# A two-layer diffusion backbone on eight cores: the fourth panel's first two groups side by side, tile 3's rows held behind a rounding, the second tile's transposes inside the second pool group

## The chip, the cores and the metric

One Trainium2 chip, one program on its 8 cores; each core computes its own 256 of the 2048 latent tokens, and no core speaks to another. The metric is the device time of the slowest core in microseconds, the median of several executions. Each core has TensorE (PE, matmuls), VectorE (DVE), ScalarE (ACT), GpSimd (POOL) and SyncE (SP), which here only issues DMAs.

## The reference

Two layers over `x` (2048 x 1024, f32), with a context prefix `ctx` (256 x 1024). Only what bears on the change is kept here:

```python
def reference(x, c, ctx, c_ctx, ada_w, ada_b, norm_w, hgrn_w_in, ...):
    # layer 0: gated recurrence over the tokens, in both directions
    shift, scale, gate = _adaln(c, ada_w[0], ada_b[0])          # silu(c) @ w + b, in three parts
    hx = rmsnorm(x, norm_w[0]) * (1.0 + scale) + shift
    s_f, s_b = hgrn2_final_states(hc, hgrn_w_in[0], lbs[0])     # the context's last states
    x = x + gate * hgrn2_mixer(hx, hgrn_w_in[0], lbs[0], gnorm_w, hgrn_w_out[0], s_f, s_b)
    # layer 1: pooling mixer
    hx = rmsnorm(x, norm_w[1]) * (1.0 + scale) + shift
    x = x + gate * pool_mixer(hx, rows, GRID_W, pool_w_in[0], pool_w_grp[0], pool_scale[0], pool_w_out[0])
    return rmsnorm(x, final_norm_w)

def _hgrn2_gates(h, w_in, lb):
    f_f, f_b, i = jnp.split(h @ w_in[:, :3 * W], 3, axis=-1)
    f = lb[d] + (1.0 - lb[d]) * jax.nn.sigmoid(f_pre)           # per direction d
    # keys 1 - f, decays log(f), values i

def gla_final_state(k, v, log_f, s0):
    # per chunk: b = cumsum(log_f), k_end = k * exp(b_last - b), u = k_end^T v; s = exp(b_last) * s + u

def pool_mixer(h, ...):
    u, z = jnp.split(h @ w_in, 2, axis=-1)
    # centred means of u by groups, minus u, times w_grp, times silu(z), @ w_out
```

## The kernel before, in words

**Exactness.** Products are kept near f32 by splitting both operands: a part rounded to fp32r (`h_hi`, `w_hi`), the remainder of the tokens in fp32r (`h_lo`), the remainder of the weights in bf16 (`w_lo`), with the tokens in bf16 (`h_bf`). A *group* is one tile of 128 tokens times one *panel* of 1024 x 512 weights: 16 *high* matmuls (`h_hi` and `h_lo` by `w_hi`, 8 slices k, L1668 and L1669), then 8 *low* ones (`h_bf` by `w_lo`, L1680), into one bank of PSUM.

**Panels come in pieces.** A panel has 4 pieces q of 512 KB (two slices each). SyncE loads a piece into one of a few raw buffers (`load_piece`; a buffer is free when the remainder of its last piece is cut), ScalarE rounds it to `w_hi` (`cut_round`, L736, counts `hi_done`), and VectorE (`cut_rest`, L1133, counts `lo_dve`) or GpSimd (L626, L628) cuts the remainder to `w_lo`.

**Tiles of tokens.** A core walks 18 tiles: those of 7 other blocks, nearest first, two of the context, two of its own (`slot` is the block, `o` the tile in it). For tile n >= 2: `load_natural` (rows as they lie, `xnat`) and `load_turned` (transposed, `xt`) on SyncE; `chunk_stats` on ScalarE (squares, root; L705 to L708); `chunk_diag` on VectorE (root times identity, L1093); `spread_rstd` on TensorE (L1706); `chunk_norm` on VectorE (L1099); `chunk_mod` on ScalarE (L719); `split_chunk` on VectorE (`h_hi` L1111, `h_lo` L1114) and `chunk_bf` on ScalarE (L728).

**Order of the work.** `GROUPS` lists all groups; a loop over t in each engine's program walks them, and each engine's order is written out by hand. Kind F is a gate (a *unit* u), kind V a value. Groups 0 to 5 are the *opening*: three panels (2, 0, 1) against tiles 0 and 1, side by side, piece by piece, as the condition's weights (`ada`) and pieces arrive; functions `open_high(g, q)` and `open_low(g, q)` do one piece of one group. From group 6 (`NOPEN`) on, groups go one after the other through `wide_group`. Groups 6 and 7 are unit 2 and unit 3: tiles 0 and 1 by the fourth panel (`OPEN` = 3). Groups 8 and 9 are tile 2's values, 10 and 11 tile 3's, 12 to 15 the gates of slot 1, which bring panels 4 and 5.

**A unit's chain.** VectorE clamps the group's bank (`unit_clamp`, L1275), ScalarE takes exponential and logarithm (`unit_exp` L812, `unit_log` L819), VectorE multiplies by the bound (L1281 for units 0 and 1, L1349 later), ScalarE `unit_bound` (L824), VectorE subtracts and rounds to `lf_hi` (L1290, L1369), GpSimd cuts `lf_lo` (L637), TensorE sums the decays over the tile (`decay_sums(u, "own")` and for the first tile of a slot `"rest"`, L1840 and L1841), VectorE takes keys (L1307), ScalarE their exponential (`key_exp`, L806), TensorE the product with the values (`state_parts`, L1858), VectorE adds the state (L1382, L1383). The carry from tile to tile is one row (`carry_over`, L1252 to L1264). These steps are placed by tick, the group's index plus a fixed distance; TensorE does those due in tick t between the high and the low matmuls of group t (`between=earlier_units`):

```python
OWN_TICK = {u: tick_of(g) + 2 for u, g in enumerate(UNITS)}
REST_TICK = {u: tick_of(g) + 3 for u, g in enumerate(UNITS) if has_rest(u)}
```

In order of time around the first part of the change, TensorE did: opening; group 6 high, own sum of unit 0, group 6 low; group 7 high, rest of unit 0, own of unit 1, state of unit 0, spread for tile 3, group 7 low; group 8 high, own of unit 2, state of unit 1, low; group 9 high, rest of unit 2, own of unit 3, state of unit 2, low; group 10 high, state of unit 3, spread for tile 4, low.

**Pool layer.** `x1` is the residual after layer 0. For each tile p: squares and root on ScalarE (`row_rms`), scaled halves on VectorE (L1545) and ScalarE (L985), 8 transposes on TensorE (`turn_residual(p)`, L2024), modulation on both (L1552, L992), split on VectorE (`second_tokens`, L1560 and L1561). Groups PU + 0 and + 1 are tile 0 by panels 22 and 23, PU + 2 and + 3 tile 1 by the same. Group PU + 2 waits for tile 1's split by halves (`h1_half`). GpSimd cuts panel 23's remainders.

## Time and profile before

| | |
|---|---|
| three runs | 741.23, 741.35, 764.29 us; median 741.35 |
| the profiled execution | 747.72 us |
| its span on core 3, the slowest | 745.9 us, granted clock 0.990 |
| spans of cores 0 to 7 | 737.3, 732.8, 735.4, 745.9, 743.5, 733.7, 731.6, 735.6 us |
| busy, core 3 | TensorE 711.5 us (95%), VectorE 500.4 (67%), ScalarE 430.0 (58%), GpSimd 333.4 (45%) |
| high matmuls L1668, L1669 | 560 each, 418 and 393 ns mean |

The profile is of one execution, read on its slowest core; times in rows are microseconds from the start of that core's span. In a timeline a row is start, duration, engine, line, operation, output <- inputs, shape and count; in brackets the idle time of the engine ahead of it and what ended it. A matmul's duration is longer than the distance to the next, as they overlap; the work is read from start to start. The granted clock is the share of full speed (2.4 GHz) that TensorE had. PEld is TensorE's weight load, beside its matmuls.

### The profile page before, as it was taken

What the parts mean: (1) busy time and instruction counts of PE and PEld (TensorE: products, weight loads), DVE (VectorE), ACT (ScalarE), POOL (GpSimd) and SP (SyncE); (2) the same over time, 40 slices, a digit from 0 to 9 for tenths busy, and PEclk for the clock granted to TensorE, in tenths of its full rate; (3) what the DMA queues carried; (4) which work ended last, traced back from release to release, by engine and by line L of the source; (5) the groups of instructions that cost most, each with busy time, mean ns of one, the idle gap of its engine ahead of it and who ended that gap; (6) DMA issues with size and microseconds to landing.
All of it is one profiled execution on the core that took longest, in us unless ns stands there. A gap on an engine that the chain in (4) does not pass through costs nothing. (4 is left out here: it accounts for less than half of the span.)

```text
span 745.9 us, 11045 instructions; the slowest of 8 cores (731.6 to 745.9 us)
## 1 busy us (share of the span) xinstructions
PE 711.5 (95%) x4028; PEld 528.2 (71%) x4028; DVE 500.4 (67%) x815; ACT 430.0 (58%) x829; POOL 333.4 (45%) x256
## 2 busy tenths in 40 slices
PE   4889799999999999999999999999989999989996
PEld 2445476777777777776777667768989988667975
DVE  2546697796876869769779642844667777582345
ACT  2424777366575553444444546437698878575653
POOL 0000448177193102002002175266978887669940
PEclk9989899999999999999999999999999999999999
DMA  8999717236061552562642234025644444486601
GB/s 209 236 248 285 248 39 248 78 118 203 30 194 60 177 194 90 189 198 85 194 145 85 85 103 123 2 84 177 198 117 143 138 142 138 147 240 189 207 1 56
DMA packets 37477, 108.96 MB, mean 146 GB/s; under 512 B 3504, under 2 KB 12976, under 8 KB 37424
## 3 DMA queue, kind: packets, MB, share of 16 engines
q1 hardware_dynamic: 37424, 108.26, 47.7%
q8 instruction: 32, 0.52, 0.3%
q14 instruction: 21, 0.17, 0.1%
HBM read 107.20 MB, written 1.05 MB: 145 GB/s over the span
## 5 line engine op out<-in xcount | busy, mean ns | idle before, releaser
L1668 PE MATMUL bank<-w_hi,h_hi 128*128 128x512 f32 x560 | 234.0, 418 | 2.3 <-ACT w_hi L736 1.8
L1669 PE MATMUL bank<-w_hi,h_lo 128*128 128x512 f32 x560 | 220.1, 393 | 0.0
L637 POOL TENSOR_TENSOR lf_lo<-e_t,lf_hi 128x512 bf16<-128x512 f32 x36 | 52.7, 1465 | 256.2 <-DVE lf_hi L1369 249.5
L626 POOL TENSOR_TENSOR w_lo<-raw,w_hi 128x512 bf16<-128x512 f32 x83 | 111.6, 1344 | 110.8 <-ACT w_hi L736 99.3
L1680 PE MATMUL bank<-w_lo,h_bf 128*128 128x512 bf16 x560 | 133.4, 380 | 2.0 <-DVE w_lo L1133 1.9
L736 ACT ACTIVATE w_hi<-raw 128x1024 fp32r<-128x1024 f32 x92 | 94.8, 1050 | 60.6 <-DMA raw<-w_pan 60.6
L1668 PEld LDWEIGHTS bank<-w_hi,h_hi 128*128 128x128 f32 x560 | 106.2, 190 | 31.4 <-ACT w_hi L736 2.7
L1669 PEld LDWEIGHTS bank<-w_hi,h_lo 128*128 128x128 f32 x560 | 106.1, 190 | 22.8 <-issue 0.7
L628 POOL TENSOR_TENSOR w_lo<-raw,w_hi 128x512 bf16<-128x512 f32 x83 | 116.7, 1406 | 0.0
L1680 PEld LDWEIGHTS bank<-w_lo,h_bf 128*128 128x128 bf16 x560 | 52.9, 98 | 60.0 <-issue 6.6
L1690 PE MATMUL bank<-h_hi,w_hi 128*128 128x256 f32 x320 | 82.4, 296 | 1.4 <-DVE zs L1452 1.4
L1691 PE MATMUL bank<-h_lo,w_hi 128*128 128x256 f32 x320 | 78.0, 282 | 0.0
L1690 PEld LDWEIGHTS bank<-h_hi,w_hi 128*128 128x128 f32 x320 | 60.8, 190 | 3.7 <-DVE zs L1452 2.2
L806 ACT ACTIVATE k_til<-k_til 128x512 f32<-128x512 f32 x36 | 22.6, 628 | 69.0 <-DVE k_til L1307 69.0
L1691 PEld LDWEIGHTS bank<-h_lo,w_hi 128*128 128x128 f32 x320 | 61.0, 190 | 0.3 <-issue 0.2
L719 ACT ACTIVATE xt<-xt,gadd,gmul 128x128 f32<-128x128 f32 x128 | 50.9, 483 | 7.5 <-DVE xt L1099 7.5
L1235 DVE SCALAR_TENSOR_TENSOR acc<-raw,sil,acc 128x1024 f32<-128x1024 f32 x28 | 41.7, 1488 | 18.4 <-DMA raw<-ada_late 17.8
L812 ACT ACTIVATE e_t<-g_t 128x512 f32<-128x512 f32 x36 | 22.8, 633 | 43.7 <-DVE g_t L1275 43.7
L1694 PE MATMUL bank<-h_bf,w_lo 128*128 128x256 bf16 x320 | 41.9, 274 | 0.0
L824 ACT ACTIVATE e_t<-e_t 128x512 f32<-128x512 f32 x36 | 22.7, 632 | 31.4 <-DVE e_t L1349 29.7
L1858 PEld LDWEIGHTS bank<-v_sb,k_til 128*128 128x128 f32 x288 | 37.6, 192 | 3.5 <-issue 1.3
L1858 PE MATMUL bank<-v_sb,k_til 128*128 128x128 f32 x288 | 38.2, 275 | 0.2 <-ACT v_sb L861 0.2
(241 smaller groups left out, 1218.1 us busy)
## 6 DMA issues: line engine op xcount, KB each, us to landing
raw<-w_pan SPq DMA_DIRECT2D x92, 512.0 KB, 4.8
raw<-ada_late SPq DMA_DIRECT2D x36, 512.0 KB, 4.5
acc<-w_pan SPq DMA_DIRECT2D x20, 512.0 KB, 5.7
xt<-x_turn SPq DMA_DIRECT2D x18, 512.0 KB, 4.6
ada_ring<-ada SPq DMA_DIRECT2D x16, 512.0 KB, 14.3
xnat<-x_nat SPq DMA_DIRECT2D x16, 512.0 KB, 4.7
x<-x_nat SPq DMA_DIRECT2D x2, 512.0 KB, 6.1
wg<-w_grp SPq DMA_DIRECT2D x1, 1024.0 KB, 8.4
```

The costliest lines, as they stand in the source:

```text
L626: pool.tensor_tensor(w_lo[:, b, 2 * q, :], raw(i)[:, 0:HALF], w_hi[:, b, 2 * q, :].bitcast(FP32), ALU.subtract)
L628: pool.tensor_tensor(w_lo[:, b, 2 * q + 1, :], raw(i)[:, HALF:2 * HALF], w_hi[:, b, 2 * q + 1, :].bitcast(FP32), ALU.subtract).then_inc(s[ ...
L637: pool.tensor_tensor(lf_lo[:, u % 2, :], e_t[:, u % 2, :], lf_hi[:, u % 2, :].bitcast(FP32), ALU.subtract).then_inc(s["f_lo"], 1)
L719: ins = act.activation(xt[:, n % 2, k, :], xt[:, n % 2, k, :], ACT.Identity, scale=gmul[:, row, k:k + 1], bias=gadd[:, row, k:k + 1])
L736: act.activation(w_hi[:, PANEL_BUF[n], 2 * q:2 * q + 2, :], raw(i).rearrange("p (k n) -> p k n", n=HALF), ACT.Copy).then_inc(s["hi_done"], 1)
L1668: pe.matmul(dst, hi[:, k, c], w_hi[:, b, k, :], start=(k == 0), stop=False)
L1669: pe.matmul(dst, lo[:, k, c], w_hi[:, b, k, :], start=False, stop=False)
L1680: ins = pe.matmul(dst, bf[:, k, c], w_lo[:, b, k, :], start=False, stop=(k == KT - 1))
L1690: pe.matmul(dst, w_hi[:, b, k, c], h_hi[:, k, :], start=(k == 0), stop=False)
L1691: pe.matmul(dst, w_hi[:, b, k, c], h_lo[:, k, :], start=False, stop=False)
L1694: ins = pe.matmul(dst, w_lo[:, b, k, c], h_bf[:, k, :], start=False, stop=(k == KT - 1))
L1858: ins = pe.matmul(bank[U0 + half][:, c], k_til[:, u % 2, c], v_sb[:, tile, half * HALF + j * P:half * HALF + (j + 1) * P], start=(first an ...
```

## The change

**TensorE.** Groups 6 and 7 leave the loop. Their high matmuls go piece by piece, both groups on one piece before the next; then the own sum of unit 0, the low matmuls of 6 and of 7, the rest of unit 0, the own sum of unit 1, the state of unit 0. The loop begins at group 8. The spread for tile 2 goes from ahead of group 4's last piece to behind it; that for tile 3 goes from group 7 to group 8. `turn_residual(1)` goes from behind group PU + 0 to the middle of PU + 1's high matmuls.

**SyncE.** Tile 2's natural rows come behind all pieces of the opening, and tile 3's wait for the rounding of the fourth panel's third piece.

**ScalarE.** Tile 2's squares go behind the rounding of the fourth panel's piece 0, its modulation is done in two halves about unit 1's bound, tile 3's squares go behind unit 2's logarithm in tick 6. The one-row copies of the triangle (`tri_b`, `tri_r`) come from VectorE. In the pool layer three roundings of panel 23 come behind tile 0, one behind tile 1's rows, instead of two and two.

**VectorE.** Tile 2's diagonal comes behind the opening's last remainder and its norm behind the clamps of units 0 and 1; the third and fourth remainders of the fourth panel are cut behind unit 0 and inside unit 1, instead of inside unit 1 and behind it; tile 2 is split whole ahead of unit 2's multiply; tile 3's diagonal comes at the end of tick 6 and its norm in tick 7.

```diff
--- before.py
+++ after.py
@@ -440,11 +440,11 @@
-            return {0: [2], 7: [3]}.get(t, []) if t < 8 else chunk_jobs(t, 2)
+            return chunk_jobs(t, 2) if t >= 8 else []
...
-            return {7: [3]}.get(t, []) if t < 8 else chunk_jobs(t, 2)
+            return [3] if t == 8 else chunk_jobs(t, 2) if t > 8 else []
@@ -555,12 +555,12 @@
                     sp.dma_start(tri_in[:, :, :], consts[:, 1:5, :]).then_inc(s["const_in"], 16)
-                if q == 2:
-                    load_natural(2)
+            load_natural(2)
             load_piece(PIECE_OF["w", OPEN, 0])
...
                 load_piece(PIECE_OF["w", OPEN, q])
+            sp.wait_ge(s["hi_done"], w_index(OPEN, 2) + 1)
             load_natural(3)
@@ -711,14 +711,15 @@
-            def chunk_mod(n):
+            def chunk_mod(n, ks=range(KT)):
...
                 act.wait_ge(s["xs_done"], n + 1)
-                for k in range(KT):
+                for k in ks:
                     ins = act.activation(xt[:, n % 2, k, :], xt[:, n % 2, k, :], ACT.Identity,
                                          scale=gmul[:, row, k:k + 1], bias=gadd[:, row, k:k + 1])
-                ins.then_inc(s["mod_done"], 1)
+                if KT - 1 in ks:
+                    ins.then_inc(s["mod_done"], 1)
@@ -793,8 +794,6 @@
                 cut_round(OPEN_PANEL[0], q)
-                if q == NQ - 1:
-                    chunk_stats(2)
                 cut_round(OPEN_PANEL[1], q)
@@ -824,6 +823,7 @@
             cut_round(OPEN, 0)
+            chunk_stats(2)
             cut_round(OPEN, 1)
@@ -832,9 +832,9 @@
             unit_log(1)
+            chunk_mod(2, range(KT // 2))
             unit_bound(1)
-            chunk_mod(2)
-            chunk_stats(3)
+            chunk_mod(2, range(KT // 2, KT))
@@ -843,10 +843,16 @@
                         key_exp(k_u)
+                    if k_u == 3:
+                        act.activation(tri_b[0:1, 0, :], ones[0:1, :], ACT.Copy).then_inc(s["tri_done"], 1)
+                        act.activation(tri_r[0:1, 0, :], ones[0:1, :], ACT.Copy).then_inc(s["tri_done"], 1)
                 if kind == "F":
...
                     unit_log(u)
+                    if t == NOPEN:
+                        chunk_stats(3)
                 else:
@@ -985,8 +991,7 @@
                 if p == 1:
-                    for q in range(2, 4):
-                        cut_round(PANEL_PU + 1, q)
+                    cut_round(PANEL_PU + 1, 3)
                 act.wait_ge(s["x1_tr"], 2 * p + 2)
@@ -996,7 +1001,7 @@
                 if p == 0:
-                    for q in range(2):
+                    for q in range(3):
                         cut_round(PANEL_PU + 1, q)
@@ -1197,8 +1202,6 @@
                 cut_rest(OPEN_PANEL[1], q)
-                if q == NQ - 1:
-                    chunk_diag(2)
                 if q == 2:
@@ -1281,7 +1284,7 @@
                 if u == 1:
-                    cut_rest(OPEN, 2)
+                    cut_rest(OPEN, 3)
                 dve.wait_ge(s["f_l2"], u + 1)
@@ -1289,12 +1292,13 @@
-            chunk_norm(2)
+            chunk_diag(2)
             unit_clamp(0)
             unit_clamp(1)
+            chunk_norm(2)
             first_unit(0)
+            cut_rest(OPEN, 2)
             first_unit(1)
-            cut_rest(OPEN, 3)
@@ -1308,10 +1312,6 @@
                         carry_over(k_u)
-                    if k_u == 3:
-                        step(dve.tensor_copy(tri_r[0:1, 0, :], ones[0:1, :]))
-                        dve.tensor_copy(tri_b[0:1, 0, :], ones[0:1, :]).then_inc(s["tri_done"], 1)
                 for n in chunk_jobs(t, 1):
@@ -1323,8 +1323,6 @@
                         chunk_diag(n + 1)
-                if t == 4:
-                    chunk_diag(3)
                 for late in pieces[ahead:]:
@@ -1341,13 +1339,17 @@
                         carry_over(k_u)
-                    for n in chunk_split(t):
+                    splits = chunk_split(t) if t > NOPEN else []
+                    for n in splits:
                         split_chunk(n, ("hi",))
...
                         late_piece(late)
+                    if t == NOPEN:
+                        split_chunk(2)
+                    if t == NOPEN + 1:
+                        chunk_norm(3)
                     dve.wait_ge(s["f_l1"], u + 1)
                     dve.tensor_tensor(e, e, bound_row(slot)[:, c], ALU.mult).then_inc(s["f_m"], 1)
-                    splits = chunk_split(t)
                     for n in splits:
@@ -1369,6 +1371,8 @@
                         dve.tensor_tensor(g, g, l, ALU.add).then_inc(s["f_g"], 1)
+                    if t == NOPEN:
+                        chunk_diag(3)
                 for before in (u for u in units_at(U_TICK, t) if GROUPS[UNITS[u]][2] == 1):
@@ -1653,7 +1657,7 @@
-            def wide_group(g, dst, parts, tile, ks=range(KT), ready=None, between=None, halves=None, bf_count=0):
+            def wide_group(g, dst, parts, tile, ks=range(KT), ready=None, between=None, halves=None, bf_count=0, midway=None):
@@ -1667,6 +1671,8 @@
                     pe.matmul(dst, lo[:, k, c], w_hi[:, b, k, :], start=False, stop=False)
+                    if midway and k == KT // 2 - 1:
+                        midway()
                 if between:
@@ -1813,11 +1819,11 @@
                     turn_cond(q + 1)
-                else:
+                open_high(4, q)
+                open_low(4, q)
+                if q == NQ - 1:
                     pe.wait_ge(s["mod_ready"], NQ)
                     spread_rstd(2)
-                open_high(4, q)
-                open_low(4, q)
                 open_high(5, q)
@@ -1836,7 +1842,7 @@
                     if slot == 1:
-                        pe.wait_ge(s["tri_done"], 2)
+                        pe.wait_ge(s["tri_done"], 3)
                 pe.matmul(x, tri_r[:, m, :], lf_hi[:, u % 2, :], start=first, stop=False, skip_group_check=True)
@@ -1869,7 +1875,24 @@
-            for t in range(NOPEN, G_HEAD):
+            bank_free(pe, NOPEN)
+            open_high(NOPEN, 0)
+            bank_free(pe, NOPEN + 1)
+            open_high(NOPEN + 1, 0)
+            for q in range(1, NQ):
+                open_high(NOPEN, q)
+                open_high(NOPEN + 1, q)
+            pe.wait_ge(s["tri_done"], 1)
+            decay_sums(0, "own")
+            for q in range(NQ):
+                open_low(NOPEN, q)
+            for q in range(NQ):
+                open_low(NOPEN + 1, q)
+            decay_sums(0, "rest")
+            decay_sums(1, "own")
+            state_parts(0)
+            for t in range(NOPEN + 2, G_HEAD):
                 kind, slot, o, half, _ = GROUPS[t]
@@ -1879,8 +1902,6 @@
-                    if t == 6:
-                        pe.wait_ge(s["tri_done"], 1)
                     for u in units_at(REST_TICK, t):
@@ -2030,9 +2051,8 @@
                 wide_group(G_PU + i, bank[OUT_BANK[i]][:, :], tokens, i // 2,
-                           halves=("h1_half", "h1_done") if i % 2 == 0 else None)
-                if i == 0:
-                    turn_residual(1)
+                           halves=("h1_half", "h1_done") if i % 2 == 0 else None,
+                           midway=(lambda: turn_residual(1)) if i == 1 else None)
```

## Rows read from the trace of the kernel before

**Rows 1.** windows, core 3: groups 6-7, slow stretch, 8-9, 10 (last four: clock, DMA)

```profile
76.86:97.76 20.90, 17.15 (x66) 10.97 (x65) 14.72 (x23) 15.59 (x30) 7.57 (x5) 0.84 0.61 213
82.08:91.70 9.62, 7.70 (x21) 4.57 (x22) 7.78 (x12) 8.05 (x19) 3.47 (x2) 0.68 0.49 146
97.76:111.70 13.94, 13.94 (x72) 10.13 (x71) 12.54 (x18) 11.83 (x23) 7.03 (x6) 1.00 0.05 17
111.70:119.39 7.69, 6.76 (x36) 5.06 (x35) 7.04 (x7) 5.28 (x9) 7.69 (x7) 1.00 0.98 335
```

**Rows 2.** timeline of TensorE, core 3, groups 6 to 9: start, duration, what, idle before

```profile
79.23 0.50 PE L1668 MATMUL bank<-w_hi,h_hi 128*128 128x512 f32 x1 [0.18 <-ACT w_hi L736]
...
82.08 0.80 PE L1668 MATMUL bank<-w_hi,h_hi 128*128 128x512 f32 x1 [1.66 <-ACT w_hi L736]
...
88.49 0.85 PE L1680 MATMUL bank<-w_lo,h_bf 128*128 128x512 bf16 x2 [1.91 <-DVE w_lo L1133]
...
97.76 0.58 PE L1668 MATMUL bank<-w_hi,h_hi 128*128 128x512 f32 x1
...
101.62 0.40 PE L1840 MATMUL bank<-lf_hi,tri_r 128*128 128x512 f32 x1
...
102.08 1.05 PE L1858 MATMUL bank<-v_sb,k_til 128*128 128x128 f32 x8
102.97 1.89 PE L1680 MATMUL bank<-w_lo,h_bf 128*128 128x512 bf16 x8
104.51 0.58 PE L1668 MATMUL bank<-w_hi,h_hi 128*128 128x512 f32 x1
```

**Rows 3.** timeline of TensorE, core 3, group 10 and the start of 11

```profile
115.55 1.05 PE L1858 MATMUL bank<-v_sb,k_til 128*128 128x128 f32 x8
117.53 0.49 PE L1706 MATMUL bank<-diag,ones 128*128 128x128 f32 x2 [0.93 <-DVE diag L1093]
...
119.39 0.58 PE L1668 MATMUL bank<-w_hi,h_hi 128*128 128x512 f32 x1
```

**Rows 4.** timeline of ScalarE, core 3, end of the opening to group 9

```profile
68.05 1.04 ACT L705 ACTIVATE xnat<-xnat 128x1024 f32<-128x1024 f32 x1
...
72.44 1.06 ACT L736 ACTIVATE w_hi<-raw 128x1024 fp32r<-128x1024 f32 x1 [0.81 <-DMA raw<-w_pan]
...
78.12 1.06 ACT L736 ACTIVATE w_hi<-acc 128x1024 fp32r<-128x1024 f32 x1 [0.84 <-DMA acc<-w_pan]
...
80.99 1.04 ACT L736 ACTIVATE w_hi<-acc 128x1024 fp32r<-128x1024 f32 x1
...
101.80 3.17 ACT L719 ACTIVATE xt<-xt,gadd,gmul 128x128 f32<-128x128 f32 x8
...
106.78 0.61 ACT L806 ACTIVATE k_til<-k_til 128x512 f32<-128x512 f32 x1
```

**Rows 5.** timeline of VectorE, core 3, the same stretch and group 10

```profile
72.06 1.22 DVE L1133 TENSOR_TENSOR w_lo<-acc,w_hi 128x1024 bf16<-128x1024 f32 x1
...
82.85 1.33 DVE L1281 TENSOR_TENSOR e_t<-e_t,lbv 128x512 f32<-128x512 f32 x1 [0.58 <-ACT l_t L819]
...
106.09 2.29 DVE L1114 TENSOR_TENSOR h_lo<-xt,h_hi 128x1024 fp32r<-128x1024 f32 x1
...
113.64 1.31 DVE L1313 CAST tri_r<-ones 1x128 fp32r<-1x128 f32 x1
```

**Rows 6.** timeline of GpSimd, core 3, unit 1's remainder

```profile
87.38 2.19 POOL L637 TENSOR_TENSOR lf_lo<-e_t,lf_hi 128x512 bf16<-128x512 f32 x1 [3.75 <-DVE lf_hi L1290]
```

**Rows 7.** timeline of TensorE, core 3, second tile's transposes and third pool group

```profile
667.62 1.09 PE L2024 MATMUL bank<-ident,xn 128*128 128x128 f32 x8 [1.76 <-DVE xn L1545]
...
674.06 0.58 PE L1668 MATMUL bank<-w_hi,h_hi 128*128 128x512 f32 x1
```

**Rows 8.** timeline of VectorE, core 3, second tile's last low half

```profile
674.07 1.66 DVE L1561 TENSOR_TENSOR h_lo<-hf,h_hi 128x512 fp32r<-128x512 f32 x1
```

**Rows 9.** timeline of GpSimd, core 3, last remainder of the second pool panel

```profile
672.02 1.73 POOL L628 TENSOR_TENSOR w_lo<-raw,w_hi 128x512 bf16<-128x512 f32 x1
```

## The prediction

> **What bounds the kernel now.** I read the busy shares first, then TensorE's busy time by stretch, then its timeline where the diff touches it, then the other engines' beside it. TensorE is busy 95% of the span (the table above), so its waits, its slow stretches and its own work count, and another engine only where TensorE waits for it. The fourth panel's first two groups (6 and 7) hold TensorE from 76.86 to 97.76: 20.90 us with 17.15 busy, at a granted clock of 0.84 [rows 1]. The reader is to see three waits there, 0.18 and 1.66 us for ScalarE's roundings of the panel's last pieces and 1.91 us for VectorE's remainder of the fourth [rows 2]; and a stretch from 82.08 to 91.70 at a mean clock of 0.68, in part 1.2 GHz and not 2.4 [rows 1]. Group 10 has one more wait, 0.93 us, for tile 4's diagonal [rows 3]. In the pool layer the second tile's transposes wait 1.76 us [rows 7].
>
> **The change, part by part.** TensorE's prices from start to start at full clock [rows 2]: a group's 16 high matmuls 97.76 to 101.62, 3.86 us; a pair of decay sums 0.46; four state products 0.89; 8 low matmuls 102.97 to 104.51, 1.54. Spreading a root over the partitions is 0.3: the diagonal's start to the group's end, 117.53 to 119.39 [rows 3], less 1.54. In the chains below a step over half a panel takes ScalarE 0.6 us (106.78 [rows 4]), VectorE 0.6 to 0.7, half of its 1.22 for a whole one (72.06 [rows 5]), and GpSimd 1.3 alone.
>
> *Opening.* Tile 2's squares and root, 1.6 us from 68.05, move behind the rounding of the fourth panel's piece 0 [rows 4]. The opening's last two roundings and remainders come earlier (the remainder of 72.06 [rows 5] at about 71.1), and the transfers of pieces 2 and 3, issued as those buffers come free, by 0.7 and 1.0 us. Piece 0 is rounded at 73.5 [rows 4], so tile 2's diagonal is ready at 73.5 + 1.6 + 0.3 = 75.4. TensorE now asks for it one group later, at 74.07 + 1.34 = 75.4. I take 0; if it is late it costs 1.6 at most, the whole of the squares. Tile 2's rows now come behind three pieces and have until 73.5: nothing. SyncE's hold of tile 3's rows until the third rounding (now 78.4) also holds panel 4's first pieces, queued behind, by about 2 us; ScalarE rounds these after 101: nothing. If that cover went, 2 us.
>
> *Groups 6 and 7 side by side.* A rounded piece now feeds 8 matmuls, 1.93 us, so from 76.9 the pieces are wanted at 76.9, 78.8, 80.7 and 82.6. The third and fourth were rounded at 79.1 and 82.0 [rows 4] and come 0.7 earlier: no wait. The high parts end at 84.6, a decay sum at 85.0, and the low parts want the third and fourth remainders at 86.0 and 86.4. VectorE: unit 0 rounded 81.5, third remainder 82.7, unit 1's multiply 1.33 (its long form beside GpSimd [rows 5]) 84.0, sum 84.6, fourth remainder 85.8. No wait. Lows end at 88.1, two decay sums and unit 0's state products at 90.0; its keys are there (VectorE 87.8, ScalarE 88.4), and GpSimd has unit 1's remainder at 88.5. Group 8 needs tile 2 split: VectorE clamps to 88.4 and splits (0.68, 1.14) to 90.2; ScalarE's two halves of the modulation end at 85.7. So **group 8 starts at 90.2, not 97.76: 7.6 less**, of which 3.75 are the waits, 0.3 the spread that moves on, and the rest clock.
>
> *What is late next.* ScalarE: exponential and log of unit 2 89.6, tile 3's squares and root 91.2, bound 91.8; VectorE rounds 92.9, GpSimd 94.2; TensorE asks at 94.1. Then keys of unit 1 93.8, clamp 94.4, carry rows 96.0, norm of tile 3 (its spread ends 96.0) 97.2, multiply 97.8, bound 98.4, rounding 99.9, GpSimd 101.2, asked for at 101.9. ScalarE modulates tile 3 (3.17 [rows 4]) to 101.6, rounds two pieces of panel 4 to 103.5, and only then does unit 2's key exponential, 104.0. TensorE is there at 102.1: **a new wait of 1.9 us** in group 9, where there is none now [rows 1]. Tile 3's split, its low half in the long form of 2.29 [rows 5], is done at 104.9. Group 10 starts at 106.5 and asks for its diagonal at 111.2, where I have it at 111.2. The two one-row copies (113.64 and the next, 2.5 us [rows 5]) have left the queue ahead of it; on ScalarE they are under half a microsecond and nobody queues on them. Group 11 starts at 113.0, not 119.39 [rows 3]: **6.4 us less**. TensorE's own work from 76.86 is 5 x 5.40 + 6 x 0.46 + 4 x 0.89 + 2 x 0.3 = 33.9 of the 42.53, so no more than 8.6 can go. Behind it other engines have had their slack, and the lead carries to the end.
>
> The long forms deserve a look. VectorE's multiply at 82.85 ran while GpSimd worked and took 1.33 us, and GpSimd's remainder at 87.38 took 2.19 beside a VectorE remainder [rows 5, 6]. The Trainium skill (SBUF — State Buffer, "SBUF: two separate sides") says that of two such operations the second blocks until the first ends. By that rule the third remainder, starting with GpSimd's unit 0, could push GpSimd to 83.9 and the multiply to 84.5, 0.5 us more than in my chain, and the time would be 735.8.
>
> *Pool layer.* The transposes move into group 1, behind 8 high matmuls. Group 0 ends at 665.5, these 8 at 667.5, and the transposes start at 667.6 as now [rows 7]: the wait is filled. But VectorE's chain behind them starts no sooner and ends its last low half at 675.7 [rows 8]; group 2 wants it for its second half, 1.87 after its start, now 675.93. Group 1 ends its highs at 670.4 and then waits for GpSimd's last remainder (673.75 now [rows 9], some 0.7 earlier as the third rounding moves ahead), so group 2 starts at 673.6 and waits to 675.7. Gain 0.2; bounds 0 and 1.76. The third rounding ends just where the second tile's squares begin; 0.5 if late.
>
> **Sum.** 6.4 + 0.2 = 6.6 us, from the profiled execution's 747.72 (span 745.9) to 741.1. I allow 0.6 less for another core, whose fourth piece may land later: 6.0. That execution is 6.4 above the median; the gain lies behind the opening, whose length it does not hang on, so I take it off the median: 741.35 - 6.0 = **735.3 us**.
>
> **Rivals.**
> *The clock falls again.* The wait of 1.66 us stood just ahead of the slow stretch, and the new one is 1.9. The slow clock costs what 20.90 - 3.75 - 0.3 - 13.3 leaves, 3.5 us. Gain 2.5: 738.9. Against: after the pool layer's 1.76 the groups run on at full rate (667.62 to 674.06 holds 0.85 of transposes and a group of 5.4 with 0.2 over [rows 7]). The Trainium skill (TensorE: Matmul & The Clock Gate, "What's actually happening") has the low clock as the default that recent activity lifts; a long wait lowers activity, which speaks for this rival.
> *The chain costs more.* ScalarE and VectorE are busy 32.7 and 34.3 us of the 42.5 from group 6 to 11 [rows 1]; in 36 us their queues leave little room. A microsecond at each of three waits (unit 2's sum, unit 3's, state products): gain 3, 738.3.
> *ScalarE becomes the bound, slower.* In front of unit 3's key exponential stand tile 3's modulation, four roundings and tile 4's squares; I have it at 109.6. TensorE took those products at 115.55 [rows 3]. If it comes over 5.9 us later than my chain the lead is gone, and waits of that size bring 3.5 us of slow clock: 744.8. Against: that is as much again as the roundings and the squares together.
> *It doesn't do what it says.* The last pieces come with the data queue, not with their buffers, and the low parts wait for the fourth remainder until the old 88.4 [rows 2]. Group 8 starts at 92.4, 2.2 later, and some of it is lost to the end: 737.0.
>
> **How the numbers follow.** Forecast 0.55, data late 0.10, chain 0.17, clock 0.12, slower 0.06. Range: all 8.6 and 0.2 off the median, 732.5; the middle rivals, with 0.9 for the clock and a wait together, reach 739.8. Over 2% (14.8 us, about what a measurement of this kernel tells from no change) is beyond every case: faster 0.01, slower 0.01, within 0.98.
>
> **What would show it.** Right: 13.3 us from group 6's first matmul to group 8's, no wait there, clock near 1; a wait of about 2 us for keys in group 9; none for the diagonal in group 10; in the pool layer no wait at the transposes, 1.3 us before group 1's last lows. Wrong: more than 15 us for groups 6 and 7, slow matmuls after group 9, or group 11 less than 4 us ahead.

## The result, and the profile after

The changed kernel took 738.25 us (median of 20 executions) beside 746.23 for the kernel before on the same chip: a ratio of 0.9909, with an interval of 0.988 to 0.9939 over the runs that nothing disturbed. On the 741.35 us of the table above that is 734.6, between 732.5 and 736.8; I had said 735.3. The change takes some 7 us away, and 4.5 to 9 is what the interval holds.

The profiled execution of after took 742.71 us. Its slowest core is 6, with a span of 740.9; the other seven lie between 726.8 and 733.9. From the page:

```profile
PE 704.7 (95%) x3982; PEld 526.9 (71%) x4028; DVE 495.7 (67%) x813; ACT 431.4 (58%) x831; POOL 331.6 (45%) x256
...
PEclk9999999999999999999999999999999999999999
```

TensorE is busy for 95% of it, as before, and its clock row has no dip left. The same row of before has two:

```profile
PEclk9989899999999999999999999999999999999999
```

The windows of core 6 answer to [rows 1]: groups 6 and 7, groups 8 and 9, group 10 (the columns are length, busy time of TensorE, its weight loads, VectorE, ScalarE and GpSimd, granted clock, DMA share, GB/s).

```profile
76.12:90.52 14.40, 13.85 (x64) 9.22 (x63) 12.16 (x17) 12.81 (x25) 6.04 (x4) 1.00 0.72 246
90.52:107.13 16.61, 14.59 (x72) 10.30 (x73) 15.63 (x24) 12.99 (x26) 6.56 (x5) 1.00 0.18 63
107.13:113.61 6.48, 6.43 (x36) 4.97 (x35) 5.08 (x5) 6.11 (x13) 6.48 (x6) 1.00 0.83 255
```

Groups 6 and 7 hold TensorE for 14.40 us instead of 20.90, at a granted clock of 1.00 instead of 0.84; groups 8 and 9 are longer, 16.61 with 14.59 busy instead of 13.94; group 10 is 6.48 instead of 7.69. Together 37.49 instead of 42.53. TensorE's timeline shows what is left (answers to [rows 2] and [rows 3]):

```profile
85.88 2.33 PE L1753 MATMUL bank<-w_lo,h_bf 128*128 128x512 bf16 x10 [0.21 <-DVE w_lo L1138]
...
90.52 0.50 PE L1672 MATMUL bank<-w_hi,h_hi 128*128 128x512 f32 x1 [0.27 <-DVE h_lo L1119]
...
94.66 0.51 PE L1846 MATMUL bank<-lf_hi,tri_r 128*128 128x512 f32 x1 [0.22 <-POOL lf_lo L637]
...
104.59 1.16 PE L1864 MATMUL bank<-v_sb,k_til 128*128 128x128 f32 x8 [1.75 <-ACT k_til L805]
...
111.85 0.39 PE L1712 MATMUL bank<-diag,ones 128*128 128x128 f32 x2
```

The waits of 1.66 and 1.91 us are gone, and so is the diagonal's at 111.85; one new wait of 1.75 us, for unit 2's keys, stands in group 9. On ScalarE those keys stand where the prediction had them, behind the modulation of tile 3 (98.95) and two roundings of panel 4 (102.03):

```profile
98.95 3.18 ACT L719 ACTIVATE xt<-xt,gadd,gmul 128x128 f32<-128x128 f32 x8
...
102.03 1.99 ACT L737 ACTIVATE w_hi<-raw 128x1024 fp32r<-128x1024 f32 x2
...
103.93 0.61 ACT L805 ACTIVATE k_til<-k_til 128x512 f32<-128x512 f32 x1
```

**All eight cores.** One execution records every core, and they differ more than kernels do, so I read the same stretches on all eight and take their medians: from group 6's first matmul to group 8's, to group 11's, from there to the first pool group, and from that to the span's end.

```
                      6 to 8 (range)          6 to 11   11 to pool   pool to end
before                20.30 (19.88 to 20.90)    41.99     537.67       85.70
after                 14.81 (13.24 to 16.47)    37.91     536.95       85.03
after, another run    13.62                     36.73     536.55       85.02
after, a third run    14.26                     38.00     535.20       85.05
```

By these, 4.1 us go between group 6 and group 11, and 0.67 in the pool stretch: 4.8 in the first execution of after, 5.9 in the second, 4.6 in the third. What is left of the timed 7 lies in the opening and the middle, where the cores scatter by several microseconds in either kernel, and I can't put it down to an edit. The opening also picks the slowest core, which is what is timed: core 3 of before starts group 6 at 76.86 and core 6 of after at 76.12, while all other cores of the two, but for core 4 of before, have started it by 71.57. No edit here touches that. Three cores of after do as forecast. Core 1:

```profile
70.72:84.01 13.29, 13.29 (x64) 9.21 (x62) 12.24 (x17) 12.10 (x23) 4.70 (x3) 1.00 0.69 245
84.01:107.14 23.13, 21.14 (x108) 15.28 (x107) 20.72 (x28) 19.43 (x39) 13.08 (x10) 1.00 0.39 131
```

13.29 us without a wait, and 36.42 to group 11, where I had 13.3 and 36.1. The other five need 14.4 to 16.5. Core 0 has the widest stretch; first TensorE, then ScalarE:

```profile
78.07 0.50 PE L1744 MATMUL bank<-w_hi,h_hi 128*128 128x512 f32 x1 [0.87 <-ACT w_hi L737]
...
80.68 0.47 PE L1846 MATMUL bank<-lf_hi,tri_r 128*128 128x512 f32 x1 [0.50 <-POOL lf_lo L637]
```

```profile
72.17 1.06 ACT L737 ACTIVATE w_hi<-raw 128x1024 fp32r<-128x1024 f32 x1 [3.78 <-DMA raw<-w_pan]
73.14 0.61 ACT L811 ACTIVATE e_t<-g_t 128x512 f32<-128x512 f32 x1
73.66 1.04 ACT L737 ACTIVATE w_hi<-acc 128x1024 fp32r<-128x1024 f32 x1
74.61 0.62 ACT L818 ACTIVATE l_t<-e_t 128x512 f32<-128x512 f32 x1
75.13 0.62 ACT L811 ACTIVATE e_t<-g_t 128x512 f32<-128x512 f32 x1
76.44 0.64 ACT L823 ACTIVATE e_t<-e_t 128x512 f32<-128x512 f32 x1 [0.70 <-DVE e_t L1284]
76.98 1.04 ACT L737 ACTIVATE w_hi<-acc 128x1024 fp32r<-128x1024 f32 x1
```

Read the second fence from its first line. The panel's second piece comes late, ScalarE waits 3.78 us for it, and all of unit 0's and unit 1's work stands behind that wait in its queue; the third and fourth roundings (73.66, 76.98) wait for no data at all. The first decay sum comes 80.68 - 72.17 = 8.51 us after that rounding began, and group 8, at 87.53 on this core, 15.36 us after it. On all five late cores of this execution the two distances are 8.50 to 8.53 and 15.34 to 15.37; on the three others they are 9.91 to 10.05 and 15.75 to 15.81, and there TensorE's own work sets group 8, 13.29 after group 6. So the second piece is in time if its rounding begins 15.36 - 13.29 = 2.1 us before group 6. Core 1's begins 2.5 before. Core 0's begins 1.1 after (72.17 less 71.06), and group 8 comes 2.1 + 1.1 = 3.2 us late: 16.47, as measured.

**Pool layer.** TensorE of core 6, which answers to [rows 7]; counted from 0, pool group 2 (the third) starts at 669.10 and group 3 at 674.50:

```profile
663.37 1.09 PE L2045 MATMUL bank<-ident,xn 128*128 128x128 f32 x8
...
668.85 0.60 PE L1686 MATMUL bank<-w_lo,h_bf 128*128 128x512 bf16 x2 [1.23 <-POOL w_lo L628]
669.10 0.58 PE L1672 MATMUL bank<-w_hi,h_hi 128*128 128x512 f32 x1
...
674.50 0.58 PE L1672 MATMUL bank<-w_hi,h_hi 128*128 128x512 f32 x1
```

No wait ahead of the transposes (1.76 before), 1.23 for GpSimd's last remainder, and none in the next group: 674.50 less 669.10 is 5.40, a full group.

### The profile page after: what moved, and what is told of

Read it like the earlier page. It is cut to its first block and busy times, and to the rows that moved or that the text cites. A ratio compares the mean times of both kernels' runs of the same rounds, so it can differ in the third digit from the quotient of the medians.

```text
span 740.9 us, 11000 instructions; the slowest of 8 cores (726.8 to 740.9 us)
## 1 busy us (share of the span) xinstructions
PE 704.7 (95%) x3982; PEld 526.9 (71%) x4028; DVE 495.7 (67%) x813; ACT 431.4 (58%) x831; POOL 331.6 (45%) x256
## 5 line engine op out<-in xcount | busy, mean ns | idle before, releaser
L1672 PE MATMUL bank<-w_hi,h_hi 128*128 128x512 f32 x544 | 225.6, 415 | 0.8 <-DVE h_lo L1565 0.5
L1673 PE MATMUL bank<-w_hi,h_lo 128*128 128x512 f32 x544 | 212.6, 391 | 0.0
L1686 PE MATMUL bank<-w_lo,h_bf 128*128 128x512 bf16 x515 | 122.7, 379 | 2.9 <-POOL w_lo L628 1.2
L1672 PEld LDWEIGHTS bank<-w_hi,h_hi 128*128 128x128 f32 x544 | 102.4, 188 | 28.0 <-issue 1.7
L1673 PEld LDWEIGHTS bank<-w_hi,h_lo 128*128 128x128 f32 x544 | 102.3, 188 | 21.9 <-issue 0.7
L1686 PEld LDWEIGHTS bank<-w_lo,h_bf 128*128 128x128 bf16 x544 | 51.4, 98 | 57.0 <-issue 6.0
L811 ACT ACTIVATE e_t<-g_t 128x512 f32<-128x512 f32 x36 | 22.8, 632 | 41.7 <-DVE g_t L1278 41.7
```

What stands on the lines that cost most here:

```text
L1672: pe.matmul(dst, hi[:, k, c], w_hi[:, b, k, :], start=(k == 0), stop=False)
L1673: pe.matmul(dst, lo[:, k, c], w_hi[:, b, k, :], start=False, stop=False)
L1686: ins = pe.matmul(dst, bf[:, k, c], w_lo[:, b, k, :], start=False, stop=(k == KT - 1))
```

## The experiments

Each edit changes only the order of work or the engine of a small step; none leaves out computation. Each kernel was timed beside runs of the kernel before in the same job; the ratios are to that, with intervals of 95%. The stretches are medians over the eight cores.

**The same kernel again** (after_again, no edit).

> The changed kernel once more, as the measure for the others. From the profile of the changed kernel: group 6's first matmul to group 8's 13.3 us on cores whose second piece of the fourth panel is there in time and 14.4 to 16.5 on the others, to group 11's 36.4 to 39.6; first pool group to the end of the span 85.0 us; a wait of 1.8 us before unit 2's state products. Total 4 to 8 us under the kernel before.

Ratio 0.9921 [0.9889, 0.9952], 736.12 us. Three cores (0, 2 and 7) had the late second piece, again with 8.5 us from its rounding to the sum. The gain repeats; which cores are late doesn't.

**The pool part alone** (pool_only).

```
 # before, plus:
 if p == 1: cut_round(PANEL_PU + 1, 3)              # was 2 and 3
 if p == 0: for q in range(3): cut_round(...)       # was range(2)
 wide_group(G_PU + i, ..., midway=turn_residual(1) if i == 1)
```

> The kernel before with the pool layer's part of the change alone. My theory: this part is worth what the span behind the first pool group lost, 0.67 us on every core (85.70 to 85.03), and the stretch from group 6 to 11 stays at 41 to 42.5 us. Total 0.7 us less, which the timed rounds can't tell from none. Rival: the shortening belongs to the earlier head (buffers and transfers that run ahead), and the span behind the first pool group stays at 85.7.

1.0017 [0.9978, 1.0055], 742.23 us. The time alone can't tell this from nothing, but the stretch from the first pool group to the end can: 85.03 instead of 85.70, and 84.96 to 85.10 on all cores. So this part is worth 0.67 us; from group 6 to 11 this kernel takes 41.37 us, so what that stretch gained is not of this part.

**Which half of it** (rounding_back): after, with the roundings two and two again, the transposes left inside group 1.

```
-cut_round(PANEL_PU + 1, 3)          # p == 1
+for q in range(2, 4): cut_round(PANEL_PU + 1, q)
-for q in range(3): cut_round(...)   # p == 0
+for q in range(2): cut_round(...)
```

> The changed kernel with panel 23's roundings two and two again, transposes still inside group 1. My theory: the third rounding then ends some 5 us later, GpSimd's last remainder 0.8 us later, and group 1's last lows wait 2.0 instead of 1.2 us: the pool part's gain falls from 0.67 to near 0. Rival: the gain is VectorE's chain, which starts no later, and group 2's second half hides the later remainder: 0.67 stays.

One execution, 737.36 us. The stretch is 85.65 (85.62 to 85.72 on the cores): as before the change. TensorE of its core 0, and of pool_only's:

```profile
658.37 0.60 PE L1687 MATMUL bank<-w_lo,h_bf 128*128 128x512 bf16 x2 [1.85 <-POOL w_lo L628]
```

```profile
660.67 0.60 PE L1681 MATMUL bank<-w_lo,h_bf 128*128 128x512 bf16 x2 [1.22 <-POOL w_lo L628]
```

The filled wait of 1.76 at the transposes becomes a wait of 1.85 at the last low parts: the move of the transposes alone gives nothing, and the third rounding, moved ahead, gives the 0.63 between the two rows.

**Groups 6 and 7 one after the other** (in_turn), all else as in after.

```
+open_high(6, 0..3); decay_sums(0, "own"); open_low(6, 0..3)
+open_high(7, 0..3); decay_sums(0, "rest"); decay_sums(1, "own")
+state_parts(0); open_low(7, 0..3)
-open_high(6, q); open_high(7, q) by turns, then the sums, then the lows
```

> The changed kernel with groups 6 and 7 one after the other again, all else as changed. My theory: side by side is what fills the waits. In turn, TensorE wants the fourth piece 2.8 us after group 6's start and it comes at 4.4, its remainder at 8.9: waits of some 1.7 and 1.5 us come back, and a slow stretch may follow; group 6 to 8 takes 16.6 us at full clock and up to 20, and all of the head's gain but 1 to 2 us goes. Rival: the earlier roundings and remainders (squares of tile 2 moved) and the whole split ahead of unit 2 make the gain, and the order of the two groups little: 13.3 to 15 us.

0.9957 [0.9915, 0.9999], 741.6 us. Groups 6 and 7 take 18.98 us (15.91 to 21.07) and group 11 comes 41.67 after group 6: within 0.4 of before. Side by side is what the head's gain is made of. The timed ratios alone would not show it: this one and that of after_again, 0.9921 in the same job, have overlapping intervals. Two cores show what comes back. Core 0, TensorE's waits and the window that they stand at the start of:

```profile
79.69 0.69 PE L1744 MATMUL bank<-w_hi,h_hi 128*128 128x512 f32 x1 [2.12 <-ACT w_hi L737]
...
82.29 0.77 PE L1846 MATMUL bank<-lf_hi,tri_r 128*128 128x512 f32 x1 [0.63 <-POOL lf_lo L637]
```

```profile
80.00:90.00 10.00, 9.37 (x29) 5.33 (x29) 9.45 (x13) 8.90 (x20) 3.42 (x2) 0.67 0.70 226
```

And core 2:

```profile
73.53 0.50 PE L1744 MATMUL bank<-w_hi,h_hi 128*128 128x512 f32 x1 [0.57 <-ACT w_hi L737]
...
76.12 0.47 PE L1846 MATMUL bank<-lf_hi,tri_r 128*128 128x512 f32 x1 [1.40 <-POOL lf_lo L637]
```

```profile
70.00:80.00 10.00, 7.76 (x33) 4.89 (x33) 9.28 (x13) 8.86 (x18) 3.23 (x3) 1.00 0.73 266
```

With waits of 2.12 and 0.63 us core 0's clock is 0.67 for the next ten microseconds, and 29 matmuls fill 9.37 of them; with 0.57 and 1.40 core 2's stays at 1.00, from 80 to 90 too. The other six cores sort by the first of the two waits: with 1.14 and 1.27 us (cores 1 and 5) the ten microseconds from the decay sum stand at 1.00, with 1.64 to 2.12 (cores 3, 4, 6, 7) at 0.70 to 0.83; the second was 1.03 to 1.39 on all six.

**Tile 3's rows without the hold** (no_hold): the wait on SyncE that the change added is left out.

```
-sp.wait_ge(s["hi_done"], w_index(OPEN, 2) + 1)
```

> The changed kernel without SyncE's hold of tile 3's rows. My theory: the last two pieces are issued ahead of these rows anyway and land first, so all stretches stay within 0.3 us. Rival: the megabyte of tile 3 shares the data engines with them, at 0.4 MB a microsecond up to 2.4 us; the last pieces are rounded later and group 6 to 8 grows by 1 us or more.

0.9934 [0.9901, 0.9968], 738.89 us; 15.26 and 38.47 for the two stretches. Four cores (0, 2, 4, 6) were late, each through the second piece. On none did the fourth piece's rounding wait for data; the third's did on cores 3 and 7, 1.33 and 0.64 us. The second piece is issued ahead of tile 3's rows with the hold or without, but without it these are issued while it is still under way. On core 2 its rounding begins at 72.85, and SyncE had issued tile 3's first rows over 5 us before:

```profile
67.52 0.33 SPq L498 DMA_DIRECT2D xnat<-x_nat  x1
```

The stretch to group 8 is 15.26, where after_again in the same job has 13.62, so the rival's 1 us or more is not excluded. Against it, tri_vector (below), which has the hold, had a core as late (16.88 us to group 8, against 17.09 here). Beside a scatter of some 3 us between cores, what the hold is worth stays open.

**Tile 2's turned rows behind the four pieces** (turned_last), my attempt to bring the second piece in time.

```
-load_piece(0); load_turned(2); load_piece(1..3)
+load_piece(0..3); load_turned(2)
```

> The changed kernel with tile 2's turned rows loaded behind all pieces of the fourth panel, not ahead of its second. My theory: on cores where group 6 to 8 takes 15.5 to 16.5 us the second piece lands last and everything on ScalarE and VectorE hangs on its rounding (8.5 us from there to the first decay sum); it lands up to 1.3 us earlier, and on those cores the stretch falls to 14.3 to 15.3, on the others it stays at 13.3. Rival: tile 2's norm now waits for its rows, holds VectorE ahead of unit 0, and the stretch grows by 1 us or more on all cores.

0.995 [0.9905, 0.9995], 739.58 us. My theory fell and the rival stood: 16.1 us on the median core, and none under 14.96. The second piece is now rounded in time (core 2: at 65.43, 2.75 ahead of group 6), but VectorE's norm of tile 2 waits for the rows, ahead of unit 0's multiply:

```profile
70.44 1.22 DVE L1103 TENSOR_TENSOR xt<-xt,bank 128x1024 f32<-128x1024 f32 x1 [2.65 <-DMA xt<-x_turn]
71.58 0.68 DVE L1283 TENSOR_TENSOR e_t<-e_t,lbv 128x512 f32<-128x512 f32 x1
```

One of the two transfers is late whichever goes first. That fits a queue that is limited by its data in this stretch and not by its order; no run varied the amount.

**Tile 2's squares, diagonal and spread at their old places** (squares_early).

```
+load_natural(2); chunk_stats(2); chunk_diag(2); spread_rstd(2)   # inside the opening's last piece, as before
-the same four behind it
```

> The changed kernel with tile 2's rows, squares, diagonal and spread back at their old places in the opening. My theory: this part hands out the last two pieces' buffers 0.7 to 1.0 us earlier and no more; undone, the last piece comes about 0.7 us later, which cores short of data feel and the others don't: group 6 to 8 up by 0 to 1 us, group 6 to 11 the same. Rival: it is the main part of the head's gain, and group 6 to 8 goes up by 2 us or more.

0.9916 [0.9875, 0.9958], 735.97 us; 14.13 and 37.25. No gain of the opening's reorder can be seen: without it the kernel is at least as fast. With it TensorE waits at the spread on six of eight cores, 0.2 to 0.5 us in after, up to 1.47 in after_again and up to 1.36 in key_first (below), which has the change's order here; without it on none. Core 3 of key_first, VectorE, GpSimd and TensorE:

```profile
65.88 1.04 DVE L1101 TENSOR_SCALAR diag<-ident,rstd 128x128 f32<-128x128 f32 x1 [2.92 <-ACT rstd L708]
```

```profile
65.58 1.26 POOL L628 TENSOR_TENSOR w_lo<-raw,w_hi 128x512 bf16<-128x512 f32 x1
```

```profile
67.02 0.46 PE L1715 MATMUL bank<-diag,ones 128*128 128x128 f32 x2 [1.17 <-issue]
```

The diagonal, 0.28 us on core 3 of squares_early where GpSimd is idle, took 1.04 here: it ended at 66.92, just behind GpSimd's half remainder at 66.84, and TensorE waited 1.17.

**The one-row copies back on VectorE** (tri_vector).

```
-act.activation(tri_b ...); act.activation(tri_r ...)     # ScalarE
+dve.tensor_copy(tri_r ...); dve.tensor_copy(tri_b ...)   # VectorE, as before
```

> The changed kernel with the two one-row copies of the triangle back on VectorE, ahead of tile 4's diagonal. My theory: the diagonal, now 1 us ahead of TensorE, comes 2.5 us later, and a wait of about 1.5 us for it returns in group 10; group 6 to 8 unchanged, to group 11 up by 1.5 us. Rival: the copies are hidden and nothing moves, since the state products of group 9 wait for ScalarE whatever VectorE does.

0.9972 [0.9935, 1.0009], 739.06 us. From group 8 to group 11 it takes 24.76 us instead of 23.11, and the diagonal's wait of [rows 3] is back (core 3; 1.36 to 1.39 on five others too; cores 5 and 6 are told of under *The clock* below):

```profile
107.63 0.49 PE L1712 MATMUL bank<-diag,ones 128*128 128x128 f32 x2 [1.37 <-DVE diag L1094]
```

**The key exponential ahead of the roundings** (key_first): panel 4's first four roundings go behind the key exponentials of units 2 and 3.

```
-pieces = weight_pieces(t)
+pieces = weight_pieces(t) if t not in (7, 8) else []
     key_exp(k_u)
+    if t in (8, 9): round weight_pieces(t - 1)
```

> The changed kernel with ScalarE's roundings of ticks 7 and 8 (panel 4) behind the key exponential of the next tick. My theory: these two roundings are the new wait of 1.8 us before unit 2's state products; they go behind and the wait falls to 0 to 0.3. Tile 4's diagonal, on VectorE, is then wanted 1.8 us earlier than now and some 0.7 us late, so group 6 to 11 falls by 1.0 to 1.3 us. Rival: ScalarE is the bound over the whole stretch, the delay only moves to the value copies and unit 3's keys, and group 6 to 11 stays.

0.9904 [0.9863, 0.9946], 735.94 us. Group 11 comes 35.53 after group 6, and 21.27 after group 8 instead of 23.12: the new wait is gone, and the stretch is shorter by more than the 1.0 to 1.3 us that I expected. By the timed ratios it can't be told from after. ScalarE, then TensorE, core 3:

```profile
93.55 0.61 ACT L805 ACTIVATE k_til<-k_til 128x512 f32<-128x512 f32 x1
94.07 1.99 ACT L737 ACTIVATE w_hi<-raw 128x1024 fp32r<-128x1024 f32 x2
```

```profile
94.22 1.16 PE L1867 MATMUL bank<-v_sb,k_til 128*128 128x128 f32 x8
```

The two lines of ScalarE have changed places against after, and the state products wait for nothing.

**Both mends** (both: squares_early and key_first), beside after a third time in the same job.

> The changed kernel with both edits that helped: tile 2's squares, diagonal and spread at their old places, and ScalarE's roundings of ticks 7 and 8 behind the key exponential. My theory: no wait for tile 2's diagonal in the opening, 13.3 to 14.8 us from group 6 to 8, and 21.3 instead of 23.1 from 8 to 11: group 6 to 11 at 34.6 to 36.2, and 1.5 to 3 us under the changed kernel in all. Rival: the slowest core is the one whose data come last in the opening, which no edit touches, and the timed difference from the changed kernel is under 1 us.

> The changed kernel, beside the one before on the same chip: group 6 to 11 at 36.1 to 39.6 us, total 0.990 to 0.993 of the kernel before.

0.9922 [0.988, 0.9964], 736.36 us, against 0.9932 [0.9897, 0.9968], 739.19 us. Between groups 6 and 11 it is 2.4 us shorter (35.62 against 38.00), and the intervals lie on each other: by the ratios the two are 0.7 us apart, as the rival had it. It is the best order that I found by the trace; that it is faster than the change isn't shown.

## Why the prediction came out, point by point

*Forecast.* 6.0 us less was said, and about 7 were measured, the interval including both; by the ratios of the two repetitions it is 5.9 and 5.0. Its main step stood: side by side, the third and fourth pieces are wanted later than they are rounded, and 20.90 us become 13.3. Three cores of after show that number, the median core 14.81; in_turn takes it back, and the wait of 1.9 that I said would follow is 1.75 to 1.79 on all eight cores.

*The allowance of 0.6 for another core* is the term that was mis-sized. I had reckoned with a late fourth piece. It is the second that comes late, because ScalarE waits for it with two units' work behind; it costs 0 to 3.2 us by core, 1.5 on the median of the first execution (14.81 less 13.29). The trace of before had it already. The rounding at 72.44 [rows 4] is the first piece's; the second's, on the same core 3, waits 2.19 us for its transfer and begins 1.17 us ahead of group 6:

```profile
75.69 1.06 ACT L736 ACTIVATE w_hi<-raw 128x1024 fp32r<-128x1024 f32 x1 [2.19 <-DMA raw<-w_pan]
```

By the 15.36 us measured in after that gives 15.36 - 1.17 = 14.2 from group 6 to 8 on the very core that I followed (an estimate, with the landing left as it was), and not 13.3. My chain has unit 0 rounded at 81.5 and nowhere asks for this piece. On all eight cores of before ScalarE waited for this piece, 1.65 to 4.80 us, and only on cores 1 and 6 did its rounding begin more than the needed 2.1 us ahead of group 6. The rival "data late" has the size (2.2) but not the way: in after no rounding of the fourth piece waited for data, and the third's 0.2 us at most. That the sum came close all the same is in part luck: the allowance was 0.9 too small on the median core, and 1 to 2 us of the timed 7, which the stretches don't account for, lie the other way.

*Opening.* I took 0 with 1.6 as the bound. TensorE waits for the diagonal up to 1.5 us, and squares_early shows that the reorder brings nothing measurable in return. I had the 1.6 us to the root right and missed the 0.8 more that the diagonal costs beside GpSimd; and on some cores the root itself ends only as TensorE asks (core 3 of key_first: 65.84 and 65.85).

*The hold* at nothing: not contradicted and not shown. The kernel without it had the longer stretch to group 8, 15.26 against 13.62, within the scatter of the cores.

*The long forms.* The overlap that I looked at did come. VectorE's third remainder began at 81.16, and GpSimd's unit 0 at 81.33 on core 6; VectorE's multiply stood behind it:

```profile
81.16 1.22 DVE L1138 TENSOR_TENSOR w_lo<-acc,w_hi 128x1024 bf16<-128x1024 f32 x1
82.30 1.78 DVE L1284 TENSOR_TENSOR e_t<-e_t,lbv 128x512 f32<-128x512 f32 x1
```

```profile
81.33 2.20 POOL L637 TENSOR_TENSOR lf_lo<-e_t,lf_hi 128x512 bf16<-128x512 f32 x1 [2.48 <-DVE lf_hi L1293]
```

1.78 us where I had carried 1.33, and 0.68 is what the same step takes alone: it ends at 84.08, just behind GpSimd's end at 83.53. The Trainium skill (SBUF — State Buffer, "SBUF: two separate sides") has the second of two such operations blocked for the whole of the first; these rows agree. GpSimd's 2.20, where its next such step (at 87.28) takes 1.28, is what the first decay sum waits for on a late core, so 0.9 us of it stands in the 8.5; the multiply's 0.45 comes behind that, in the 15.36. On the cores in time both were covered by TensorE's own work.

*The diagonal of group 10 and the copies.* I had the diagonal ready in the very tenth in which it was asked for; no wait came, and tri_vector prices the move at 1.65 us (24.76 less 23.11).

*The clock.* In after the rival with 0.12 did not come: behind the wait of 1.75 to 1.79 no core has a slow stretch, and on core 6 the windows with it and after it stand at 1.00. But such a fall does occur. Nine profiled executions here have that wait (after three times, rounding_back, in_turn, no_hold, turned_last, squares_early, tri_vector), on all 72 cores, and on six of these (core 6 of after_third, 1 of rounding_back, 4 of no_hold, 5 of squares_early, 5 and 6 of tri_vector) the clock falls right behind it. Core 6 of after_third, TensorE and the window from there:

```profile
96.37 1.51 PE L1864 MATMUL bank<-v_sb,k_til 128*128 128x128 f32 x8 [1.79 <-ACT k_til L805]
97.67 3.26 PE L1686 MATMUL bank<-w_lo,h_bf 128*128 128x512 bf16 x8
```

```profile
96.37:106.37 10.00, 10.00 (x46) 6.98 (x47) 6.84 (x7) 8.94 (x18) 10.00 (x8) 0.83 0.64 220
```

The state products take 1.51 us and not 1.16, the low matmuls 3.26 and not 1.89, and from group 8 to 11 it is 24.80 instead of 23.11: 1.7 us, half of the 3.5 that I had given it. On the two cores of tri_vector the loss stands in place of the diagonal's wait. All six waits were 1.78 or 1.79 us; 17 others of that length, and all 49 of 1.75 to 1.77, kept the clock. In key_first and both, where the wait is gone, none of 16 cores lost it.

So the length of a wait does not settle it by itself. On core 3 of before the matmul right behind 1.66 us took 0.80 [rows 2], core 2 of in_turn kept its clock through 0.57 and 1.40, and core 0 lost it around 2.12 and 0.63. The new wait stands alone (the last one ahead of it on core 6 is 0.22, ten microseconds earlier), and the others come in groups; what decides was not tried. The Trainium skill (TensorE: Matmul & The Clock Gate, "What's actually happening") has recent activity lift the clock; nothing here goes against it, and the rival that I drew from it came on one core in twelve, at half its price.

*ScalarE as the bound, and the costlier chain.* Neither came. Behind group 9 no wait for ScalarE is left in the head, and from group 8 to 11 it took 23.1 where I had 22.8.

*Pool layer.* I said 0.2 and it is 0.67, since I let VectorE's chain behind the transposes take as long as before. It took less: 663.37 to 670.77 on core 6, 7.40 us, where it was 667.62 to 675.73, 8.11. The difference is the first cast, VectorE and GpSimd of after, core 6, then of before, core 3:

```profile
665.47 0.51 DVE L1564 CAST h_hi<-hf 128x512 fp32r<-128x512 f32 x1
```

```profile
664.40 1.29 POOL L628 TENSOR_TENSOR w_lo<-raw,w_hi 128x512 bf16<-128x512 f32 x1
```

```profile
669.72 1.20 DVE L1560 CAST h_hi<-hf 128x512 fp32r<-128x512 f32 x1
```

```profile
669.34 1.29 POOL L628 TENSOR_TENSOR w_lo<-raw,w_hi 128x512 bf16<-128x512 f32 x1
```

In both the cast ends 0.29 us behind GpSimd's step (665.98 and 665.69; 670.92 and 670.63). What it takes in these rows is 0.3 us and the rest of what GpSimd has begun, and the earlier rounding has moved GpSimd's steps. With the roundings two and two again (rounding_back, core 0) this cast takes 1.15 us. So group 2 had its second half in time, and what the earlier rounding gave to GpSimd's last remainder, 0.63, reached the end. The wait before the last lows was forecast at 1.3 and is 1.2 on all cores.

## What to carry to other kernels

Two groups side by side on one panel halve the rate at which its pieces are wanted, and here that removed the waits and the slow clock behind them; look next at what one late piece holds up in an engine's queue, for its own rounding is the least of it. Follow the chain on every core, not on the one whose span is longest: which of them is late changes from execution to execution. When TensorE gets ahead, the order on the engines that feed it, right for the old pace, is where the gain is lost again; one swap on ScalarE was worth 1.85 us in its stretch. And read a rare loss over many executions: eight cores in order say little about one core in twelve.

## What I had not expected of the hardware

- A wait of 1.75 to 1.79 us by itself was followed by a full clock on 66 of 72 cores, and by 0.83 over the next ten microseconds on the other six; the ten microseconds after waits of 2.12 and 0.63 us stood at 0.67.
- The same transfer of the second piece was in time on three cores and up to 3.2 us late on five, in one execution of one program.
